# A hybrid decoder layer on eight cores: attention scores of two heads from 64 rows each, a new order of the first norm, and another order of block loads

## The diff under test

Scores: `q_even` and `q_odd`, each half of them zeros, become one `q_t`. A head's scores contract over its own 64 partitions, the two heads of a group are issued alternately into two pairs of banks, and the copies and clears of the padding go. The banks of u, the mixed rows and some keys move to make room.

First norm: the gain row is loaded once (4 KB, on ScalarE's queue) and spread over the partitions by two TensorE matmuls with a row of ones and a VectorE copy. The first unit takes part t = 0 ahead of t = 1, its two column blocks wait for their own left parts, and the split of b12 moves out of `x_blocks` to after later work. The first unit's second part is cut in two around the transposes of tile 6.

Loads: the gate or up block of the unit after next is asked for ahead of the raw block of down weights. The diff, cut to its core:

```diff
@@ -124,9 +124,9 @@
         x_lo = sb("x_lo", [P, NK, S], F32R)
 
 
-        k_t, u_row, vg_row, q_even, q_odd, q_row, ws_raw = overlay(
+        k_t, u_row, vg_row, q_t, _, q_row, ws_raw = overlay(
             ("k_t", [P, SBW // P, S], F32), ("u_row", [P, SW], F32), ("vg_row", [P, SW], F32),
-            ("q_even", [P, SBW // P, P], F32), ("q_odd", [P, SBW // P, P], F32), ("q_row", [P, SBW], F32),
+            ("q_t", [P, SBW // P, P], F32), ("at_q_row", [P, SBW // P, P], F32), ("q_row", [P, SBW], F32),
             ("ws_raw", [P, G, P], F32))
         *_, keep = overlay(("at_k_t", [P, SBW // P, S], F32), ("at_gated", [P, 2, SW], F32), ("at_q", [P, 2, SBW], F32),
                            ("keep", [P, S], F32))
...
@@ -229,10 +231,10 @@
 
         X_BANKS = ((0, 1), (2, 3), (4, 5), (6, 7), (0, 1), (3, 7), (4, 5), (3, 6))
 
-        FIRST_PARTS = [(g, t) for g in range(PAIRS // 2) for t in ((1, 0) if g == 0 else (0, 1))]
+        FIRST_PARTS = [(g, t) for g in range(PAIRS // 2) for t in range(2)]
 
         def first_bank(g, t):
-            return bank(((2, 6), (2, 3))[g][t])
+            return bank(((6, 2), (2, 3))[g][t])
 
         def blocks_done(p):
 
...
@@ -284,7 +286,10 @@
             return 4 + t % 4
 
         def key_bank(idx):
-            return (2, 3)[idx] if idx < 2 else idx % 2
+            return (2, 3)[idx] if idx < 2 else 7
+
+        def score_bank(n):
+            return bank(2 - 2 * (n % 2), 2)
 
         units = {}
         for names, plain, rounded in (("A", ring_a, ring_a_r), ("I", ring_i, ring_i_r), ("J", ring_j, ring_j_r),
...
@@ -519,9 +524,7 @@
                 sp.wait_ge(ffn["hid_sums"], 4 * (i + 1))
                 lefts_parts(i, slice(0, 4))
 
-            x_tile_load(0)
-            sp.dma_start(gain_pre[:, :], a["ffn1_pre_g"].broadcast_to((P, D))).then_inc(norm0["gains"], 16)
-            for n in range(1, 4):
+            for n in range(4):
                 x_tile_load(n)
             unit_load(0)
             for n in range(4, NT):
@@ -534,12 +537,14 @@
             sp.dma_start(small[:, 0:G], a["sgu_b_s"][0].rearrange("g t -> t g"),
                          allow_slow_non_contiguous=True).then_inc(mix["const"], 16)
             raw_load(0)
+            unit_load(2)
             for u in range(2, UNITS):
-                unit_load(u)
                 if u % 2 == 0 and u > 2:
                     lefts_store(u // 2 - 2)
                 if u - 2 < CHUNKS:
                     rights_store(u - 2)
+                if u + 1 < UNITS:
+                    unit_load(u + 1)
                 if u - 1 < CHUNKS:
                     raw_load(u - 1)
 
...
@@ -624,10 +629,11 @@
         @block.gpsimd
         def _(pool):
             pool.memset(half_pow[:, :], -0.5).then_inc(own_result, 1)
+            pool.memset(ones[0:1, :], 1.0).then_inc(own_result, 1)
             pool.memset(ident[:, :], 0.0).then_inc(own_result, 1)
             pool.memset(ident_bf[:, :], 0.0).then_inc(own_result, 1)
             pool.memset(causal_neg[:, :], 0.0).then_inc(own_result, 1)
-            pool.wait_ge(own_result, 4)
+            pool.wait_ge(own_result, 5)
...
@@ -659,10 +665,10 @@
 
             for n in range(4):
                 rstd_h(pool, norm0, n)
-            for b in range(2):
+            for b in (1, 3):
                 pool.wait_ge(ffn["first_hi"], b + 1)
                 pool.tensor_tensor(by_tiles(first_left(b, 1)), unit_block(0, b // 2, b % 2),
-                                   by_tiles(first_left(b, 0).bitcast(F32)), ALU.subtract).then_inc(ffn["first_lo"], 1)
+                                   by_tiles(first_left(b, 0).bitcast(F32)), ALU.subtract).then_inc(ffn["first_lo_odd"], 1)
             for p in range(PAIRS - 1):
                 for n in range(2 * p + 4, min(2 * p + 6, NT)):
                     rstd_h(pool, norm0, n)
...
@@ -725,12 +731,6 @@
                     rstd_h(pool, norm1, TILES[m], D, m)
 
 
-            pool.wait_ge(norm1["normed"], NT - 1)
-            pool.wait_ge(norm1["rstd_h"], NT)
-            pool.memset(q_even[HD:P, :, :], 0.0).then_inc(mix["padded"], 1)
-            pool.wait_ge(mix["padded"], 1)
-            pool.memset(q_odd[0:HD, :, :], 0.0).then_inc(mix["padded"], 1)
-            pool.wait_ge(mix["padded"], 2)
             pool.wait_ge(mix["ws_raw"], 16)
             pool.affine_select(out=ws_raw[:, :, :], in_=ws_raw[:, :, :], compare_op=ALU.is_ge, fill=0.0, base=0,
                                pattern=[[0, G], [-1, P]], channel_multiplier=1).then_inc(mix["masked"], 1)
...
@@ -796,12 +796,15 @@
                 act.wait_ge(x_tile[n % 4], 16 * (n // 4 + 1))
                 square_sum(x_rows[:, n % 4, :], NT + n, norm0["sum_h"], n + 1)
 
-            def x_blocks(p):
+            def x_even(p):
                 at = slice(p * P, (p + 1) * P)
                 act.wait_ge(norm0["turned"], 2 * p + 1)
                 for m, name in enumerate(("b11", "b21")):
                     act.activation(right(name, 0)[:, :, at], by_tiles(bank(X_BANKS[2 * p][m])), ACT.Copy)\
                        .then_inc(norm0["b_hi"], 1)
+
+            def x_odd(p):
+                at = slice(p * P, (p + 1) * P)
                 act.wait_ge(norm0["turned"], 2 * p + 2)
                 if p >= 2:
 
@@ -810,15 +813,15 @@
                 b12, b22 = (bank(b) for b in X_BANKS[2 * p + 1])
                 act.activation(b12_raw[:, p % 2, :], b12, ACT.Copy).then_inc(norm0["b12"], 1)
                 act.activation(right("b22", 0)[:, :, at], by_tiles(b22), ACT.Copy).then_inc(norm0["b_hi"], 1)
-                if p % 2:
-                    act.wait_ge(norm0["b12"], p + 1)
-                    if p == 1:
-
-                        act.wait_ge(ffn["first_lo"], 4)
-                    else:
-
-                        act.wait_ge(ffn["first"], 1)
-                    act.activation(b12_pairs(b12_split[:, 0]), b12_raw_pairs, ACT.Copy).then_inc(norm0["b_hi"], 1)
+
+            def b12_hi(p):
+                act.wait_ge(norm0["b12"], p + 1)
+                if p == 1:
+                    act.wait_ge(ffn["first_lo_even"], 2)
+                    act.wait_ge(ffn["first_lo_odd"], 2)
+                else:
+                    act.wait_ge(ffn["first"], 2)
+                act.activation(b12_pairs(b12_split[:, 0]), b12_raw_pairs, ACT.Copy).then_inc(norm0["b_hi"], 1)
 
             def x_sums(p):
                 at = slice(p * P, (p + 1) * P)
...
@@ -846,25 +849,32 @@
                     act.wait_ge(unit_full[u % 2], 32 * (u // 2 + 1))
                 act.activation(by_tiles(left_hi(q)), left_raw(q), ACT.Copy).then_inc(ffn["left_hi"], 1)
 
+            act.dma_start(gain_row[0:1, :], a["ffn1_pre_g"]).then_inc(norm0["gains"], 16)
             for n in range(4):
                 x_square(n)
-            x_blocks(0)
+            x_even(0)
+            x_odd(0)
+            x_even(1)
 
             act.wait_ge(unit_full[0], 32)
             for b in range(4):
                 act.activation(by_tiles(first_left(b, 0)), unit_block(0, b // 2, b % 2), ACT.Copy)\
                    .then_inc(ffn["first_hi"], 1)
-            x_blocks(1)
+            x_odd(1)
             x_square(4)
             x_square(5)
+            b12_hi(1)
             x_sums(0)
             x_square(6)
             x_square(7)
             x_sums(1)
-            x_blocks(2)
+            x_even(2)
+            x_odd(2)
             first_gate(0)
+            x_even(3)
             first_gate(1)
-            x_blocks(3)
+            x_odd(3)
+            b12_hi(3)
 
             act.wait_ge(norm0["normed"], NT)
             for q in range(2):
...
@@ -1045,7 +1055,7 @@
             for n in range(SBH):
                 if n:
                     attended(n - 1)
-                z = bank(2, 2)
+                z = score_bank(n)
                 act.wait_ge(sb_att["z"], n + 1)
                 act.activation(beta[:, n % 2, :], z, ACT.Sigmoid)
                 if n:
...
@@ -1232,38 +1242,43 @@
 
             def x_lo_odd(p):
                 x_lo_block(p, "b22", 2, X_BANKS[2 * p + 1][1])
-                if p % 2:
-                    dve.wait_ge(norm0["b_hi"], blocks_done(p))
-                    dve.tensor_tensor(b12_pairs(b12_split[:, 1]), b12_raw_pairs, b12_pairs(b12_split[:, 0]).bitcast(F32),
-                                      ALU.subtract).then_inc(norm0["b_lo"], 1)
+
+            def b12_lo(p):
+                dve.wait_ge(norm0["b_hi"], blocks_done(p))
+                dve.tensor_tensor(b12_pairs(b12_split[:, 1]), b12_raw_pairs, b12_pairs(b12_split[:, 0]).bitcast(F32),
+                                  ALU.subtract).then_inc(norm0["b_lo"], 1)
 
             def next_left_lo(q):
                 dve.wait_ge(ffn["left_hi"], q + 1)
                 dve.tensor_tensor(by_tiles(left_lo(q)), left_raw(q), by_tiles(left_hi(q).bitcast(F32)), ALU.subtract)\
                    .then_inc(ffn["left_lo"], 1)
 
-            dve.wait_ge(norm0["gains"], 16)
+            dve.wait_ge(norm0["gains"], 17)
```

(115 more changed lines are left out.)

## The program it belongs to

```python
for l in range(DEPTH):
    f = swiglu(rmsnorm(h, ffn1_pre_g[l]), ffn1_w_gate[l], ffn1_w_up[l], ffn1_w_down[l])
    h = h + 0.5 * rmsnorm(f, ffn1_post_g[l])
    n = rmsnorm(h, mix_pre_g[l])
    proj = n @ w_in[l]
    u, vg, q, k, vs = jnp.split(proj, splits, axis=-1)
    ...                      # gated u, vg: out_a
    out_b = stick_breaking_attention(heads(q), heads(k), heads(vs))   # 8 heads of 64
    ...                      # merged, w_out, cross-attention, second FFN, last norm

# stick_breaking_attention, for one block of 128 rows:
z = jnp.einsum('bhtd,bhsd->bhts', qb, kb) * scale
log_1m = jnp.where(strict, jax.nn.log_sigmoid(-z), 0.0)
suffix = lax.cumsum(log_1m, axis=log_1m.ndim - 1, reverse=True) - log_1m
a = jnp.where(strict, jnp.exp(jax.nn.log_sigmoid(z) + suffix), 0.0)
```

## Where the time went without the edit

| | before |
|---|---|
| three runs, us | 1037.31, 1050.37, 1050.14 |
| median, us | 1050.14 |
| profiled execution: its own time, us | 1037.83 |
| profiled execution: span of its slowest core (core 4), us | 1036.1 |
| spans of the 8 cores, us | 1011.6 to 1036.1 |
| granted clock of the cores | 0.964 and 0.969 on cores 4 and 5, 0.992 to 0.995 on the others |
| PE busy, us (share of the span) | 1003.4 (97%) |
| DVE / ACT / POOL busy, us | 608.1 / 477.4 / 331.6 |

### One profiled run, no edit

How to read it: one execution, slowest core, us unless ns; L and a number is a source line. 1 busy time by engine, 2 the same in 40 slices (tenths; PEclk the granted TensorE clock), 3 DMA queues, 4 the chain that set the end, 5 groups by cost and what they waited for, 6 DMA issues and landing times.

```text
span 1036.1 us, 12144 instructions; the slowest of 8 cores (1011.6 to 1036.1 us)
## 1 busy us (share of the span) xinstructions
PE 1003.4 (97%) x4682; PEld 837.3 (81%) x4682; DVE 608.1 (59%) x557; ACT 477.4 (46%) x615; POOL 331.6 (32%) x284
## 2 busy tenths in 40 slices
PE   3999999999999999999999999999999999999996
PEld 3987888888888888887888888888877898877885
DVE  5894544545554555456443805685455477569885
ACT  6733332333333333435433605455354476559773
POOL 4778577676564255233000000333000001002000
PEclk9999888888999999999999999999999999999999
DMA  8257676786732333538997745563564099999990
GB/s 258 68 147 242 208 270 227 252 281 184 220 112 70 124 112 82 152 121 239 287 329 213 205 130 172 161 176 82 146 190 122 14 301 270 307 300 269 311 299 21
DMA packets 110041, 198.71 MB, mean 192 GB/s; under 512 B 6432, under 2 KB 58144, under 8 KB 109984
## 3 DMA queue, kind: packets, MB, share of 16 engines
q1 hardware_dynamic: 108400, 192.70, 61.1%
q10 hardware_dynamic: 1584, 5.24, 1.8%
HBM read 157.03 MB, written 40.89 MB: 191 GB/s over the span
## 4 chain that ended last, share of the span: by engine, by line
PE 93%; DMA 3%; DVE 2%; ACT 1%; issue 0%; SPq 0%; POOL 0%; POOLq 0%; ACTq 0%
PE ps L1600 29%; PE ps L1602 29%; PE ps L1601 29%; PE ps L1859 1%; PE ps L1842 1%; DMA unit_raw<-in_ffn_w_gate 1%; DMA unit_raw<-in_ffn_w_up 1%; PE ps L1853 1%; PE ps L1728 1%; DMA ring_a<-in_w_in 1%; DVE ring_a_r L1185 0%; PE ps L1970 0%; PE ps L1950 0%; DVE ring_gh_r L1185 0%; DVE rights L1212 0%
## 5 line engine op out<-in xcount | busy, mean ns | idle before, releaser
L1600 PE MATMUL ps<-rights,left_ring 128*128 128x512 f32 (+1 forms) x636 | 252.0, 396 | 3.5 <-ACT sum L894 1.6
L1602 PE MATMUL ps<-rights,left_ring 128*128 128x512 f32 (+1 forms) x636 | 251.6, 396 | 0.0
L1601 PE MATMUL ps<-rights,left_ring 128*128 128x512 f32 (+1 forms) x636 | 251.6, 396 | 0.0
L1600 PEld LDWEIGHTS ps<-rights,left_ring 128*128 128x128 f32 x636 | 126.3, 199 | 28.4 <-issue 3.2
L1601 PEld LDWEIGHTS ps<-rights,left_ring 128*128 128x128 f32 x636 | 126.2, 198 | 24.0
L1602 PEld LDWEIGHTS ps<-rights,left_ring 128*128 128x128 f32 x636 | 126.2, 198 | 23.9
L1242 DVE TENSOR_TENSOR left_ring<-block_sums,left_ring 128x512 fp32r<-128x512 f32 x84 | 87.3, 1043 | 72.0 <-ACT left_ring L847 71.6
L847 ACT ACTIVATE left_ring<-unit_raw 128x512 fp32r<-128x512 f32 x63 | 39.4, 632 | 113.0 <-PE ps L1602 83.6
L1242 DVE TENSOR_TENSOR left_ring<-unit_raw,left_ring 128x512 fp32r<-128x512 f32 x63 | 60.5, 962 | 36.2 <-ACT left_ring L847 36.2
L650 POOL TENSOR_TENSOR block_sums<-unit_raw 128x512 f32<-128x512 f32 x42 | 59.9, 1427 | 67.3 <-DVE left_ring L1242 67.2
L847 ACT ACTIVATE left_ring<-block_sums 128x512 fp32r<-128x512 f32 x84 | 52.5, 626 | 40.2 <-PE ps L1602 36.9
(11 more groups left out here) (411 smaller groups left out, 2270.7 us busy)
## 6 DMA issues: line engine op xcount, KB each, us to landing
ring_def<-down_steps SPq DMA_DIRECT2D x25, 512.0 KB, 8.1
unit_raw<-in_ffn_w_gate SPq DMA_DIRECT2D x22, 512.0 KB, 7.2
unit_raw<-in_ffn_w_up SPq DMA_DIRECT2D x22, 512.0 KB, 7.0
down_raw<-in_ffn_w_down SPq DMA_DIRECT2D x11, 1024.0 KB, 6.6
down_steps<-down_sums SPq DMA_DIRECT2D x11, 1024.0 KB, 5.8
down_steps<-hid_sums SPq DMA_DIRECT2D x11, 768.0 KB, 6.4
ring_def<-in_w_in SPq DMA_DIRECT2D x14, 512.0 KB, 6.5
ring_gh<-down_steps SPq DMA_DIRECT2D x12, 512.0 KB, 7.2
```

The costliest lines, as they stand in the source:

```text
L1600: pe.matmul(dst, lh, rh, start=first, stop=False, skip_group_check=read_on_the_way)
L1601: pe.matmul(dst, lh, rl, start=False, stop=False, skip_group_check=read_on_the_way)
L1602: return pe.matmul(dst, ll, rh, start=False, stop=last, skip_group_check=read_on_the_way)
```

## Expected

TensorE, busy 97% of the span, was taken as the limit. Scores 5.5 + start 3.5 = 9 us off 1050.14 gave 1041, off the profiled execution's 1037.83 gave 1029; it took 1038 us, range 1016 to 1046.

## Timing with the edit

The edit cost 1.8% of the run time.

The changed kernel is slower: median 1053.14 us against 1043.72 us for the kernel before (four runs each), 1.0183 times as long, with a 95% interval of 1.0149 to 1.0217. Measured once more, beside the last of the experiments, it took 1046.03 against 1022.87 us, 1.0230 times (1.0198 to 1.0261). The forecast was 9 us less.

A forecast was written before the change was run, and what follows sets the result against it.

The forecast's parts named there:

- The new order of block loads: Order of the gate or up and raw block loads: claimed to take away no wait that shows, counted zero.
- The way to the slower side that was named: 64-row matmuls don't overlap and VectorE's new order stalls TensorE in the first unit: about 1053 us; chance of slower 0.03.
- Scores, 5.5 us: Scores' matmuls, 13.8 us for eight heads: 64-row halves streaming together would save 6.9 us, counted as 5.5.
- Start, 3.5 us: Start of the kernel: earlier gain and first products, limited by TensorE waiting again for normed tiles; 3.5 us kept.
- the gain there some 2 us sooner: First norm: its wait for the broadcast gain, landed at 7.99 us, shortens by about 2 us with 512 KB less ahead.
- the first products without the split of b12: First unit: products that waited 4.49 us for that split, at 23.66 us, begin at about 18.5 us.
- the brake within the start: After the first products: busy VectorE's sums and norms move up by less than 3 us, so TensorE waits for normed tiles.
- The sum without the loads: Whole kernel: scores 5.5 plus start 3.5, 9 us of 1050.14, with the block loads' order counted zero.

The follow-up runs named there:

- the last of the experiments: Changed kernel with the raw load waiting only for the two stores that read its buffer, load order and bytes kept: 1036.92 against 1022.87 us, 1.0113 times.

## Review

### Why the prediction was wrong

The main cause, which the forecast counted as zero: the gate or up block (1 MB) asked for ahead of the raw block of down weights. Put into the old kernel alone, it made it 1.0278 times as long (28 us); taken out of the changed one, it left 0.9939 of the old time. In the first FFN a loop with almost no slack runs beside TensorE: GpSimd sums a raw block, the parts are stored, the next raw block may be loaded only when the stores have landed in the single buffer, and GpSimd, which works in order, doesn't begin the sums that TensorE's next unit needs until it has had that block. A round took 18.6 us and TensorE's work on a unit 19.0. With another megabyte issued between store and load the stores land later (raw load issued 8.5 instead of 6.7 us after them) and the load lands later (7.5 instead of 6.0 us): 21.9 us a round. Over ten rounds that is 29 us more than TensorE's own pace, and 29 us is what core 6 lost between 50 and 676 us: 17 in waits for the left blocks (the split gate and up weights) and, by the granted clock of 0.93 and 0.95 from 100 to 300 us, about 12 to TensorE's lower level after them.

Point by point:

- "The new order of block loads takes away no wait that shows: it counts zero." This step failed: it cost 28 us. That TensorE doesn't wait for the moved loads says what can be won by moving them, not what can be lost. The page of before had the evidence: GpSimd's `down_sums` had 25.8 us of idle time ended almost only by the load of `down_raw`, which is the sign of a loop at its limit (on core 6 in 5 of its 10 rounds), and the change put bytes ahead of exactly that load.
- The way to the slower side that was named, 64-row matmuls that don't overlap together with a stall in the first unit, gave 1053 us. That this is the measured 1053.14 us is chance: the 64-row matmuls do overlap, and the first unit began earlier.
- Scores, 5.5 us: right in mechanism and nearly in size. A pair of heads takes 1.92 us where two heads took 3.44, 6.1 us over four pairs; from the transposes behind the first FFN to the end core 6 takes 4.7 us less in the changed kernel and 4.2 less with the load order undone. The Trainium skill, in "TensorE: Matmul & The Clock Gate", Measured speedup vs the span model, has tiles of different rows run side by side, at a span of one matmul's duration plus about 4 ns for each further tile. The trace agrees that they run together. It differs in the size: four pairs of 64-row matmuls took 0.20 us more than one head's four, 1.92 against 1.72, where an estimate by that rule gives under 0.02, and the measurement decides.
- Start, 3.5 us, from two steps. The first, the gain there some 2 us sooner by 512 KB less in the queue, failed: the first norm began at 7.8 us in the mean of the eight cores instead of 7.5, as the gain now ends with a VectorE copy of 1.22 us. The forecast had read one core that waited for the gain until 7.99 us; another had it in time and began at 7.21. The second, the first products without the split of b12, held: they began at 19.2 us in the mean instead of 24.4, forecast at 18.5. What they won was given back. With the load order undone TensorE began the seven-product part 2.6 to 4.5 us earlier on the six cores that were not held at a lower clock in the old profile. But between 56 and 160 us TensorE was busy for less time on all but one of them (by 1.6 to 3.6 us), as far as waits show for ScalarE's sums and the left blocks, and the six came to the transposes behind the first FFN at 653.5 us in the mean, against 653.2. The forecast looked for the brake within the start; it came behind it, where the loop above takes 19 us a unit whatever the start was. That the loop is this brake too is argued, not shown: it is read from two profiles, and no run with the start alone was made.
- The sum without the loads: 9 us forecast, 6.2 measured (0.9939 of 1023.7), about what the scores alone account for.

That it isn't a clock drawn down by a denser TensorE is shown: with new scores and new start but the old load order the cores were granted 0.990 to 0.996. That the loss is in the loop is shown from two sides. Three quarters of the block's bytes removed, with the order kept, brought the round to 20.0 us and core 6 to 1012.1 from 1033.4 us (one execution). With the raw load issued 3.8 us sooner after its store, all bytes and the order of the loads kept, the round came to 21.1 us and the kernel from 1.0230 to 1.0113. The first five rounds won nothing by it, as the raw block then landed later by at least what it was issued earlier; the last five won 2.3 us each. So both the bytes ahead in the queue and the wait for the stores delay the block, and what sets their shares is open. The Trainium skill, in "DMA: Bandwidth & Descriptors", Queues, rings and completion order, says that each DMA engine consumes the descriptors of a ring in order. The trace agrees: behind the 1 MB block the sums began 7.5 us after the raw load's issue, without it 6.0. How the remaining 1.4 us of the round in the quarter-block kernel divide between the 256 KB still ahead and the place in the queue wasn't measured. Nor was a second buffer for the raw block tried, which would open the loop.

### What to carry to other kernels

Before two loads in one queue are swapped, look for the one whose buffer closes a loop (load, work, store, load again): compare its round with the pace of the engine that sets the time. Here they stood at 18.6 and 19.0 us, and a megabyte put ahead of that load cost 28 us, although TensorE had waited for neither load. An engine off the path whose idle time is ended by one DMA again and again, here in every second round, is the sign to look for.

### What the runs showed of the hardware that was not expected

- Waits of 2 to 5 us cost more than themselves here. On one core of the changed kernel the matmuls of the left blocks took 0.39 us up to the wait of 3.24 us that ended at 154.81, and 0.63 us soon after it; the granted clock of 150 to 160 us was 0.83. Over the first FFN the lower level added about 12 us to 17 us of waits, an estimate from the granted clock.
- Two fp32 matmuls of 64 rows each, issued alternately into different banks, took 1.92 us for eight of 512 columns, against 1.72 us for four of 128 rows.
- From the issue of a raw load of 1 MB to the start of its sums it is 6.0 us where the stores have landed and the next block comes behind it, 7.5 us with the 1 MB block ahead, and 10.6 us when it is issued, with that block ahead, before all the stores have landed (11.8 in the first five rounds, 9.4 in the last five).
